# Moving a block's projection front behind its second score pair in a sliding-window attention layer

## What was changed

The front of block n + 2 is named after the second pair of scores of block n (`m == 1`) where it was named after the first pair (`m == 0`). The front of the sample tokens is named at the block with index 11 where it was named at index 8.

```diff
@@ -786,7 +786,7 @@
 W_ELEMS = 24576
-SFRONT = 8
+SFRONT = 11
 QK_AT = 2
@@ -1487,7 +1487,7 @@
                     o_mm(n_ - 1)
                     if n_ > 1:
                         next_norm(n_ - 2, "b")
-                if m == 0 and n_ + 2 < nblk:
+                if m == 1 and n_ + 2 < nblk:
                     frs_[n_ + 2] = blk_front(n_ + 2)
                 pvmm(n_, m, units)
```

## The program it belongs to

```python
def swa_qkv(h, w_in, q_gain, k_gain, pos):
    ...
    proj = h @ w_in
    ...
    q = rope(rms_norm(q, q_gain), pos, inv)
    k = rope(rms_norm(k, k_gain), pos, inv)
    return q, k, v

def swa_prompt(h, w_in, w_out, q_gain, k_gain, sinks):
    q, k, v = swa_qkv(h, w_in, q_gain, k_gain, jnp.arange(T, dtype=F32))
    ...
    # blocks of 128 queries, each against its own and the block of 128 keys before
    o = sink_attention(qb, kband, vband, mask, sinks).reshape(B, T, SWA_Q_HEADS * SWA_HEAD_DIM)
    return o @ w_out, k[:, T - L:], v[:, T - L:]
```

## The kernel as it stood

| | before |
|---|---|
| time, median of 3 runs | 1967.81 us (1967.57 to 1968.48) |
| profiled execution | 1966.6 us |
| its span, slowest core | 1965.0 us (cores 1957.4 to 1965.0) |
| TensorE busy | 1860.1 us, 95% |
| VectorE busy | 1084.0 us, 55% |
| ScalarE busy | 736.9 us, 37% |
| GpSimd busy | 260.2 us, 13% |

### One profiled run, no edit

One profiled execution on the slowest core, in us unless ns is written; L12 is line 12 of the kernel. 1 busy time (PEld: TensorE's weight loads), 2 busy tenths in 40 slices (PEclk: granted clock), 3 DMA queues, 4 the chain that ended last, 5 costly groups with the idle time before them and its releaser, 6 DMA issues.

```text
span 1965.0 us, 29807 instructions; the slowest of 8 cores (1957.4 to 1965.0 us)
## 1 busy us (share of the span) xinstructions
PE 1860.1 (95%) x10660; PEld 872.2 (44%) x10850; DVE 1084.0 (55%) x1544; ACT 736.9 (37%) x1199; POOL 260.2 (13%) x463
## 2 busy tenths in 40 slices
PE   4889999999999999999999998999979999999998
PEld 2434444444444444444444444444434444444443
DVE  3668777777778753433434467667643433433444
ACT  3655554454467741111111165666653111011110
POOL 2211101111111210000000014333220000000000
PEclk9899999999999999999999999999999999999999
DMA  9755744653653640813304204000063042140113
GB/s 187 177 119 139 159 146 107 157 147 117 143 147 119 143 107 1 141 20 52 49 1 70 44 1 65 2 1 4 4 97 57 1 65 42 23 65 0 33 43 134
DMA packets 103823, 153.80 MB, mean 78 GB/s; under 512 B 6464, under 2 KB 56640, under 8 KB 103616
## 3 DMA queue, kind: packets, MB, share of 16 engines
q0 software_dynamic: 59920, 59.91, 21.6%
q1 hardware_dynamic: 43760, 91.97, 14.8%
HBM read 167.08 MB, written 48.76 MB: 110 GB/s over the span
## 4 chain that ended last, share of the span: by engine, by line
PE 85%; DVE 4%; DMA 4%; issue 3%; ACT 2%; POOL 1%; DVEq 0%; another core or an unknown queue 0%; ACTq 0%; POOLq 0%; SPq 0%
PE PS L709 82%; PE PS L715 4%; DVE R L730 3%; ACT R L723 2%; DMA ss_out<-R 1%; DVE R L740 1%; DMA R<-state 1%; DMA R<-w_ret_in 1%; POOL R L730 1%; DMA R<-w_ffn_in 1%; POOL R L203 0%; DMA R<-ck 0%; POOL R L734 0%; ACT L723 0%; DVE R L759 0%
## 5 line engine op out<-in xcount | busy, mean ns | idle before, releaser
L709 PE MATMUL PS<-R 128*128 128x512 bf16 (+7 forms) x9378 | 1797.9, 351 | 56.1 <-DVE R L730 20.5
L709 PEld LDWEIGHTS PS<-R 128*128 128x128 bf16 (+3 forms) x9568 | 792.3, 99 | 974.8 <-issue 185.8
L730 DVE TENSOR_TENSOR R<-R,PS 128x1024 f32<-128x1024 f32 (+3 forms) x530 | 484.2, 921 | 614.0 <-PE PS L709 599.8
L723 ACT ACTIVATE R<-PS 128x512 bf16<-128x512 f32 (+7 forms) x674 | 413.1, 624 | 1056.5 <-PE PS L709 978.2
L723 ACT ACTIVATE R<-R 128x1024 bf16<-128x1024 f32 (+3 forms) x302 | 288.9, 970 | 133.2 <-DVE R L730 66.1
L730 DVE TENSOR_TENSOR R<-PS,R 128x128 bf16<-128x128 f32 (+8 forms) x270 | 179.1, 683 | 137.2 <-PE PS L709 74.3
L740 DVE SCALAR_TENSOR_TENSOR R<-PS,R 128x512 f32<-128x512 f32 (+2 forms) x224 | 137.3, 638 | 57.9 <-POOL R L730 35.5
L715 PE MATMUL PS<-R 128*128 128x128 bf16 (+1 forms) x1282 | 124.6, 226 | 42.4 <-ACT R L723 29.0
L730 POOL TENSOR_TENSOR R<-R 128x1 f32<-128x1 f32 (+4 forms) x238 | 151.5, 645 | 91.6 <-DVE R L730 71.2
L740 DVE SCALAR_TENSOR_TENSOR R<-R,PS 128x1024 f32<-128x1024 f32 x124 | 147.7, 1217 | 22.9 <-PE PS L709 10.8
L715 PEld LDWEIGHTS PS<-R 128*128 128x128 bf16 (+1 forms) x1282 | 88.8, 101 | 111.3 <-issue 80.4
(11 more groups left out here) (19 smaller groups left out, 42.5 us busy)
## 6 DMA issues: line engine op xcount, KB each, us to landing
R<-state SPq DMA_DIRECT2D x64, 512.0 KB, 4.1
ss_out<-R SPq DMA_DIRECT2D x64, 512.0 KB, 3.6
R<-w_ffn_in POOLq DMA_DIRECT2D x16, 1024.0 KB, 13.1
R<-xp SPq DMA_DIRECT2D x16, 512.0 KB, 12.4
R<-w_ret_in POOLq DMA_DIRECT2D x8, 1024.0 KB, 13.1
R<-w_ffn_out POOLq DMA_DIRECT2D x8, 1024.0 KB, 11.1
yp<-R SPq DMA_DIRECT2D x16, 512.0 KB, 3.3
R<-w_ffn_in POOLq DMA_DIRECT2D x8, 768.0 KB, 9.0
```

The costliest lines, as they stand in the source:

```text
L709: o = self.P.op("pe", lambda e: e.matmul(real(out), lhsT=lhsT, rhs=rhs, start=start, stop=stop), reads, writes, dur=max(0.029, self._fsz(o ...
L723: return self.P.op("act", lambda e: e.activation(out=real(out), in_=real(in_), func=func, **kw), reads, writes, dur=(0.38 if "accum_out" i ...
L730: return self.P.op(eng, lambda e: e.tensor_tensor(out=out, in0=real(in0), in1=real(in1), op=op), reads, writes, dur=self._vd(out, eng))
```

## Timing with the edit

The edit hardly moved the run time (-0.42%).

The changed kernel takes 1959.57 us (median of 12 runs; lowest 1958.75) beside 1967.83 us for the kernel before in the same job: ratio 0.9958, 95% interval 0.9939 to 0.9977, or 8.3 us less. The profiled execution's span went from 1965.0 to 1957.4 us.

The account below looks back on a forecast made before the run. TensorE was taken to set the attention loop's pace, busy 95.75 of 100 us. A third of 11.8 us idle time, 4 us, was subtracted, with 0 for the sample front and attention's end: 1967.8 - 4 = 1964 us, range 1958 to 1971.

Parts of the forecast that it names:

- What is won is TensorE's idle time: Attention loop: no instruction is removed, so only TensorE's idle time can be won; 11.8 us before score matmuls and value products.
- A third of 11.8 us: Idle time before score matmuls (7.5 us) and value products (4.3 us); scheduler already reorders by readiness, so only 4 us counted.
- The exponential of the second scores was bare: In each block, the front's 24 matmuls, about 6.1 us, moved behind the second scores cover their previously uncovered exponential.
- The sentence on the front's banks: The front's three PSUM banks, drained by VectorE with 1.2 us products, come after the second scores have taken theirs.
- The sample front and the end of the attention count 0: Sample front is the same work three blocks later; the end, 1400 to 1500 us, mostly waits on other things: 0 each.
- The rival: Front's VectorE drain delays second normalisation and next transposes; fourteen blocks wait 0.4 us longer each, about 1973 us; slower 0.19.

## Review

### Why the prediction was right

The forecast was 1964 us, 4 us less, within 1958 to 1971 us; measured were 1959.57 us, 8.3 us less. The direction held, and the size was about twice the one named.

**Main cause.** It is the order of TensorE's instructions. With nothing changed but the rank of the front's 24 matmuls, from ahead of a block's second scores to behind them, the attention layer took 6.7 us less; the whole change took 6.9 us less (334.7, 328.0 and 327.8 us, medians of the cores from the last residual sum before the attention to the sixth behind it). With the front moved and the sample tokens' front left in its old place it was 328.3 us. In the old order the front's matmuls run before the second scores and take three PSUM banks; score matmuls then wait for VectorE to drain banks, with ready work behind them, and 7 of the 62 pairs of score matmuls are split by other matmuls. In the new order the front fills the time before the second exponentials are ready, and no pair is split. The whole program gains a little more, 8.3 us. In the profiled executions the slowest core, number 4 in both, took 9.0 us less in that stretch and 1.4 us more ahead of it; before the change this core alone had a spell of lower clock in the twelve blocks behind the first (0.99 for 1.00), so not all of the 8.3 us need be the order.

**What is won is TensorE's idle time, before the score matmuls and the products with values.** This was only a third of it. On core 0, over the whole attention, the idle time before the 124 score matmuls went from 9.1 to 3.8 us and before the 496 products from 4.8 to 3.8 us. But the idle time before other matmuls and the transposes grew by 3.6 us (2.6 to 4.5 and 10.8 to 12.5 us), so that in all only 2.3 us of idle time were won (29.0 to 26.6 us). The busy time, which the prediction left out because no instruction is removed, fell by 4.9 us (305.7 to 300.9 us) with the same 2293 TensorE instructions. Some 2.2 us of this are the split pairs. The two matmuls of a score pair run at the same time when they are issued one after the other: the second ended 8 ns after the first (mean of 55 pairs), while each matmul of a split pair kept TensorE for 0.31 us, so seven splits cost 7 x 0.31 = 2.2 us. The Trainium skill, page "TensorE: Matmul & The Clock Gate", section "Part 3: Packing small matmuls — row/col tiling", says that matmuls on different row groups overlap in the array; the trace agrees, with those 8 ns. About 1 us more is an estimate from the clock: in the spells at 0.50 (1.2 GHz), 17 us long in both kernels, TensorE was busy 15.2 us before and 12.9 us after, and half of that difference is the slower clock's. Where the rest went, no run shows. Keeping all pairs together in the old order made the layer 4.8 us slower, so the splits cannot be mended by themselves.

**A third of 11.8 us, because the scheduler reorders anyway.** This is the term that was mis-sized. On core 0 the idle time before the two kinds of matmul fell by 6.3 of 13.9 us, nearly half; but most of it came back elsewhere, and the 2.3 us that were left are less than the 4 us counted. That the gain is nevertheless twice the forecast comes in the main from 4.9 us of busy time that no term of the sum held. So the direction was earned, and the nearness of the number is partly luck. A scheduler that picks by readiness did not even out the two places: its order follows the rank wherever several matmuls are ready.

**The exponential of the second scores was bare, and the front now covers it.** Said first and worth little: the products' waits for ScalarE fell from 4.2 to 3.6 us. The sentence on the front's banks, said second, came nearer: the score matmuls' waits for VectorE fell from 6.2 to 0.9 us. In a block of the kernel before, a score matmul waits 0.84 us for the front's products on VectorE while 14 products, with all their inputs there, stand behind it. The Trainium skill, page "PSUM — Partial Sum Buffer", section "Engine vs sequencer instructions", says that matmuls start and complete in program order, and this trace shows what that costs. That the bank wait is the lever and not a companion of the order is not shown: when VectorE freed the front's two q banks one product (1.2 us) earlier, the score matmuls still waited 5.1 us for it, and the layer took 0.7 us less in its old order and 0.6 us less in the new one.

**The sample front and the end of the attention count 0.** Right for the sample front, as far as the runs can tell, and wrong for the end. On top of the moved front the later place of the sample front is worth 0.5 us. Moved alone, it made the layer 2.6 us shorter, but only on cores whose granted clock in the end of the attention was 0.94 to 0.96; on those with 0.93, as before, it won nothing. Under the whole change the end fell from 96.9 to 92.9 us at a clock no higher (0.92 for 0.93), partly because ten TensorE instructions more were done in the twelve blocks ahead of it (1405 for 1395 on core 0). How those 4 us divide between work done earlier and fewer waits was not tried.

**The rival**, each block waiting 0.4 us longer because the front's drain on VectorE stands ahead of the next transposes, did not come. Over the attention on core 0 the transposes' waits for VectorE fell from 5.4 to 3.6 us. It is their waits for ScalarE that grew, from 4.3 to 8.1 us: a settled block, one whose order repeats, now waits 0.4 us before a transpose and 0.2 us before a matmul for it. Against that it lost 0.8 us of waiting for VectorE and a split pair, and its period went from 16.13 to 15.37 us.

### What to carry to other kernels

Under a list scheduler, where an independent batch of matmuls is named is its rank, and so decides which instruction stands at the head of an in-order engine. Name a filler behind the work that must not wait for it, above all when the filler takes buffers that the other work needs. Read the gain between events of the program and not between clock times: here TensorE looked less busy in the same 100 us, and was further on.

### What the hardware showed that was not expected

A split row pair has a visible price. In the seven split pairs of the kernel before, a score matmul on one half of the rows kept TensorE for 0.31 us until the next matmul started; when its partner on the other half came next, that partner ended 8 ns after it (means on core 0). And the twelve blocks, at the full clock, took the same time on all eight cores, 192.7 us in the changed kernel on each of them, where the end of the layer, with a mean granted clock of 0.91 to 0.93, spread from 90.4 to 93.8 us.
